# Two chunks behind a down projection, token tile by token tile

**Trace summary.** The page is one execution under the profiler, slowest core; times in us unless marked ns, Lnnn a source line. Parts: engine busy times, 40 slices in busy tenths (PEclk is TensorE's granted clock), DMA queues, the critical chain, the costliest instruction groups (busy, mean ns, idle before and its releaser), DMA issues.

```text
span 2036.1 us, 21471 instructions
## 1 busy us (share of the span) xinstructions
PE 1859.9 (91%) x8492; PEld 1459.7 (72%) x8492; DVE 1029.5 (51%) x1238; ACT 838.3 (41%) x1004; POOL 10.8 (1%) x25
## 2 busy tenths in 40 slices
PE   5998699987867999899999898999999998889999
PEld 3765567766636777788888666888888887668887
DVE  2626543435354544565455844554555456636543
ACT  3336433432333444354444433444444346335441
POOL 0000000000000000000000000000000000000000
PEclk8998999998877999999999758999999999559999
DMA  9652357756332565465555302655555555005651
GB/s 335 223 191 74 103 196 259 258 196 212 116 137 83 164 227 219 159 188 186 186 164 167 104 1 69 201 186 186 183 179 194 178 158 169 14 3 183 185 187 62
DMA packets 239597, 330.31 MB, mean 162 GB/s; under 512 B 11205, under 2 KB 192089, under 8 KB 239497
## 3 DMA queue, kind: packets, MB, share of 16 engines
q1 hardware_dynamic: 235872, 321.95, 47.7%
q10 hardware_dynamic: 2890, 5.39, 0.7%
q0 software_dynamic: 736, 1.60, 0.3%
HBM read 327.85 MB, written 1.05 MB: 162 GB/s over the span
## 4 chain that ended last, share of the span: by engine, by line
PE 79%; DVE 9%; DMA 4%; ACT 4%; issue 3%; SPq 1%; DVEq 0%; ACTq 0%
PE bank L395 15%; PE bank L397 15%; PE bank L396 15%; PE bank L672 7%; PE bank L673 6%; PE bank L675 6%; DVE lo L1649 2%; PE bank L419 2%; ACT hi L1093 2%; DMA raw<-in_ffn_w 2%; DMA raw<-in_od_pw_w 2%; PE bank L1000 1%; PE bank L736 1%; PE bank L978 1%; PE bank L914 1%
## 5 line engine op out<-in xcount | busy, mean ns | idle before, releaser
L1649 DVE TENSOR_TENSOR lo<-raw,hi 128x2048 fp32r<-128x2048 f32 x258 | 590.4, 2292 | 632.9 <-ACT hi L1093 632.8
L1093 ACT ACTIVATE hi<-raw 128x2048 fp32r<-128x2048 f32 x258 | 492.4, 1912 | 486.0 <-PE bank L397 176.6
L395 PE MATMUL bank<-hi,XTh 128*128 128x512 f32 (+1 forms) x1424 | 569.6, 400 | 10.1 <-DVE XTl L1676 10.1
L397 PE MATMUL bank<-hi,XTl 128*128 128x512 f32 (+1 forms) x1424 | 556.9, 391 | 0.0
L396 PE MATMUL bank<-lo,XTh 128*128 128x512 f32 (+1 forms) x1424 | 556.4, 391 | 0.0
L395 PEld LDWEIGHTS bank<-hi,XTh 128*128 128x128 f32 x1424 | 271.6, 191 | 79.2 <-issue 11.8
L397 PEld LDWEIGHTS bank<-hi,XTl 128*128 128x128 f32 x1424 | 270.5, 190 | 57.2
L396 PEld LDWEIGHTS bank<-lo,XTh 128*128 128x128 f32 x1424 | 271.7, 191 | 53.9 <-issue 1.3
L672 PE MATMUL bank<-hi,HTh 128*128 128x512 f32 x528 | 209.1, 396 | 13.8 <-DVE HTl L1676 8.5
L673 PE MATMUL bank<-lo,HTh 128*128 128x512 f32 x528 | 207.1, 392 | 0.0
L675 PE MATMUL bank<-hi,HTl 128*128 128x512 f32 x528 | 164.0, 392 | 0.0
(11 more groups left out here) (331 smaller groups left out, 1527.8 us busy)
## 6 DMA issues: line engine op xcount, KB each, us to landing
raw<-in_ffn_w_in SPq DMA_DIRECT2D x176, 512.0 KB, 4.8
raw<-in_ffn_w SPq DMA_DIRECT2D x132, 512.0 KB, 6.0
raw<-in_ada_w SPq DMA_DIRECT2D x96, 512.0 KB, 6.2
raw<-in_ffn_w_out SPq DMA_DIRECT2D x88, 512.0 KB, 3.8
raw<-in_w_mix_in SPq DMA_DIRECT2D x52, 512.0 KB, 4.7
raw<-in_od_pw_w SPq DMA_DIRECT2D x24, 512.0 KB, 6.4
raw<-in_ev_w_in SPq DMA_DIRECT2D x20, 512.0 KB, 5.9
raw<-in_w_mix_out SPq DMA_DIRECT2D x16, 512.0 KB, 3.9
```

Source lines behind the costliest of these rows:

```text
L395: pe.matmul(dst, xh, wh, start=start, stop=False)
L397: return pe.matmul(dst, xl, wh, start=False, stop=stop)
L1093: act.activation(hi[r][:, :], raw[g % RING][:, :], ACT.Copy).then_inc(*up("hi", d))
L1649: dve.tensor_tensor(lo[r][:, :], raw[g % RING][:, :], hi[r][:, :].bitcast(F32), ALU.subtract).then_inc(*up("lo", d))
```

**Starting point.**

| what | value |
|---|---|
| median of three runs | 2037.18 us |
| the profiled execution | 2037.4 us, its span 2036.1 us |
| TensorE matmuls busy | 1859.9 us, 91% of the span |
| VectorE, ScalarE busy | 51%, 41% |
| one `hi` of a slab on ScalarE (line 1093) | 1912 ns, x258 |
| one `lo` of a slab on VectorE (line 1649) | 2292 ns, x258 |
| one matmul of 512 columns (line 396) | 391 ns, x1424 |
| most that the DMA moved in a slice | 335 GB/s |
| median time to landing of half a slab, `in_ffn_w`, `in_ada_w` | 6.0 us, 6.2 us |

**Reference program.**

```python
x = x + mod_l[5] * swiglu(modulate(rmsnorm(x, ffn_norm_g[i]), mod_l[3], mod_l[4]), ...)   # first block
h = rms_norm(x, mix_norm[l]) @ w_mix_in[l]                                               # second block
x = x + y @ w_mix_out[l]
x = x + 0.5 * swiglu_2(rms_norm(x, ffn2_norm[l]), ffn2_w_in[l], ffn2_w_out[l])
...
mod_l = jnp.split((silu_c @ ada_w[i] + ada_b[i])[:, None, :], 6, axis=-1)                # "ada" quarters
log_f = jax.nn.log_sigmoid((f_logit + f_bias).astype(f32))                               # forget gate of a mixer
```

**Patch.**

`first_chunk` becomes `first_chunks(p, n, between)`: with `n` = 2, chunks 0 and 1 are multiplied for the first tile of tokens, then chunks 0 and 1 for the second; the transposes of the second tile stay behind the first half of chunk 0. The transposes of chunk 0's hidden rows (`turn_chunk(0)`) go between the last two halves. What stood between chunk 0 and chunk 1 (the first pair of `ada` quarters, `fox_z`, steps of `jobs`) now stands behind chunk 1. ScalarE and VectorE split slab `d+3` before the second tile's statistics and, on VectorE, right behind its residual. The convolution's stage (`p` = 1) keeps one chunk.

```diff
--- before.py
+++ after.py
@@ -697,29 +697,36 @@
                 products(nslab - 2, 1).then_inc(*up("used", d + nslab - 2))
                 products(nslab - 1, 1).then_inc(*up("used", d + nslab - 1))
 
-            def first_chunk(p):
+            def first_chunks(p, n, between=None):
 
                 d = first[f"up{p}"]
 
-                def products(half, t):
-                    r = (d + half) % RING
+                def products(c, half, t):
+                    r = (d + 2 * c + half) % RING
                     for k in range(4):
                         kk = 4 * half + k
-                        last = three(bank[t][:, :], XTh[:, kk, tok[t]], XTl[:, kk, tok[t]],
+                        last = three(bank[2 * c + t][:, :], XTh[:, kk, tok[t]], XTl[:, kk, tok[t]],
                                      hi[r][:, k * CH:(k + 1) * CH], lo[r][:, k * CH:(k + 1) * CH], kk == 0, kk == KD - 1)
                     return last
 
                 ready(d)
                 pe.wait_ge(*at("xt_hi", (p, 0, 1)))
                 pe.wait_ge(*at("xt_lo", (p, 0, 1)))
-                products(0, 0)
+                products(0, 0, 0)
                 turn(p, 1)
                 ready(d + 1)
-                products(1, 0)
+                products(0, 1, 0)
+                for c in range(1, n):
+                    for half in range(2):
+                        ready(d + 2 * c + half)
+                        products(c, half, 0)
                 pe.wait_ge(*at("xt_hi", (p, 1, 1)))
                 pe.wait_ge(*at("xt_lo", (p, 1, 1)))
-                products(0, 1).then_inc(*up("used", d))
-                products(1, 1).then_inc(*up("used", d + 1))
+                for c in range(n):
+                    products(c, 0, 1).then_inc(*up("used", d + 2 * c))
+                    if c:
+                        between()
+                    products(c, 1, 1).then_inc(*up("used", d + 2 * c + 1))
 
             def x_groups(c):
                 return [(bank[2 * (c % 2) + t], XTh, XTl, t) for t in range(T)]
@@ -761,10 +768,11 @@
                             pe.wait_ge(*at("row", ((0, 5, 1), (1, 0, 1), (1, 1, 1))[mod]))
                         ada_slab(l, mod, s, bank[7])
 
-                first_chunk(p)
+                first_chunks(p, 2, lambda: turn_chunk(0, bank[4]))
                 if p in SHIFTED:
                     ada_after(0)
-                for c in range(1, NC):
+                    ada_after(1)
+                for c in range(2, NC):
                     if c >= 2:
                         pe.wait_ge(*at("hidden", (f, c - 2, 1)))
                     half_chunk(d + 2 * c, 0, x_groups(c))
@@ -835,7 +843,7 @@
 
             d = first["up1"]
             pe.wait_ge(*at("mods", (1, 2, 0)))
-            first_chunk(1)
+            first_chunks(1, 1)
             pe.wait_ge(*at("tap_in", 4))
             pe.wait_ge(*at("xt_lo", (1, 1, 1)))
             for cs in range(2):
@@ -1035,17 +1043,18 @@
                 jobs = background([fox_decay(l), hgrn_decay(l)])
                 for c in range(6):
                     if c == 0:
-                        first_chunk(p)
+                        first_chunks(p, 2, lambda: None)
                         pe.wait_ge(*at("small2", (l, 2)))
                         for t in range(T):
                             for k in range(KD):
                                 last = pe.matmul(bank[7][:, t * FOX_H:(t + 1) * FOX_H], FULL[:, k, tok[t]], WF[:, k, :],
                                                  start=(k == 0), stop=(k == KD - 1))
                         last.then_inc(*up("fox_z", l))
+                    elif c == 1:
+                        jobs(1)
                     else:
-                        if c >= 2:
-                            pe.wait_ge(*at("um_act", (l, c - 2)))
-                            pe.wait_ge(*at("um_dve", (l, c - 2)))
+                        pe.wait_ge(*at("um_act", (l, c - 2)))
+                        pe.wait_ge(*at("um_dve", (l, c - 2)))
                         half_chunk(d + 2 * c, 0, x_groups(c))
                         jobs(1)
                         half_chunk(d + 2 * c + 1, 1, x_groups(c))
@@ -1348,12 +1357,15 @@
                     turn(p, 0)
                 split(d + nslab - 3 + RING)
                 split(d + nslab - 2 + RING)
+                if p < 9 and p != 1:
+                    split(d + nslab - 1 + RING)
                 rows(p, 1)
 
             def first_chunk(p):
                 d = first[f"up{p}"]
                 turn(p, 1)
-                split(d - 1 + RING)
+                if p == 1:
+                    split(d - 1 + RING)
                 if p not in SHIFTED:
                     for t in range(T):
                         act.activation(XN[:, t, :], X[:, t, :], ACT.Square,
@@ -1907,6 +1919,8 @@
 
             def rows(p, t):
                 residual(p, t)
+                if t == 1 and p < 9 and p != 1:
+                    split(first[f"up{p}"] - 1 + RING)
                 if p != 3 and p not in SHIFTED:
                     return
                 st = ST[:, 2 + t:3 + t] if p == 3 else ST[:, t:t + 1]
```

**Outcome.** Run time went up by 1.7%.

The kernel became slower: 2073.2 us (median of 4 runs, 2072.2 to 2076.5) against 2038.57 us, a ratio of 1.017 with a 95% interval of 1.0149 to 1.0191. The profiled execution after has a span of 2071.4 us; 2036.1 us was that of before.

What follows compares the result with a forecast made beforehand. TensorE was taken to bound the kernel, busy 91% of the span. Losses of 4 + 12 + 2 + 12 + 1 = 31 us were taken as 27, giving 2064 us, range 2046 to 2074; slower had a chance of 0.88.

Steps and rivals of the forecast that it cites:

- the three places of loss: First network and both mixers: places said to lose their cover, 4 + 12 + 2 us and twice 6 us.
- Almost nothing to gain: Down projections' ends: waits before the transposes stay, and the only XTl wait, 10.1 us, is hardly the nine boundaries'.
- First network, 18 us forecast: First feed-forward network: 4 us for late normalised rows, 12 for adjacent quarter pairs, 2 for slow matmuls.
- 4 us for normalised rows that come late: First network's start: slab d+3 lands some 6 us after issue, so the scale comes near 256.6 instead of 252.4.
- 12 us for the wait between two pairs of quarters: First network: three transfers of 1.05 MB take 9.4 us and ScalarE 2.5 us before the second pair's row.
- 2 us for slow matmuls: First network: matmuls after a wait take 0.63 us, not 0.39, adding 2 us.
- Mixers, twice 6 us forecast: Both mixers: small products move behind chunk 1; the logarithm's 10.5 us chain has 5.4 us cover; twice 6 us lost.
- the 5 estimated: Each mixer: 5 us lost because the logarithm's chain of about 10.5 us has a cover of 5.4 us.
- the 1 us put down: Each mixer: the slow clock raises the loss from 5 us to 6.
- Under 1 us each: The two other normalised boundaries: each loses under 1 us, entered in the sum as 1 us.
- the discount: Whole kernel: the summed loss of 31 us was taken as 27, since some transfers may land earlier.

**Why the prediction was right.**

The forecast was 2064 us, slower, and 2073.2 us were measured, inside the range of 2046 to 2074 but 0.8 us from its end. The direction and the three places of loss (the first network's start and the two mixers) were right; the sizes were not all, and that their sum came close is in part luck.

**The main cause.** The change puts work side by side on TensorE that had a chunk of products between it, and covers no wait that the kernel before had. TensorE then waits 12.79 us between two pairs of modulation quarters, for the row that ScalarE copies, and 4.8 and 3.4 us for the logarithm in the mixers. Shown by undoing each, one at a time: with the first pair of modulation quarters moved forward, and the two chunks kept, the first network's stage fell from 267.0 to 252.7 us (251.9 before) and the kernel from 2073.2 to 2058.65 us; with the products on the logarithm half a chunk later, the mixers' stages fell from 212.5 and 211.9 to 205.7 and 205.0 us (205.5 and 204.8 before), the kernel to 2061.16 us. By the stages these are 14.3 + 13.7 = 28.0 us of the 34.6 us that the medians differ by. No kernel undid both together. Of the rest, 2.4 us are in the third network and 2.5 in the stretch ahead of the change, which differs as much between executions.

**"Almost nothing to gain": right.** The only wait of a chunk's matmul for the low parts of the transposed rows (XTl), 10.1 us, was put down to another place than a boundary; the trace of the kernel before has it at 42.28 us, at the program's start. At the boundaries there was no wait for the second tile's columns to cover. The change's other part, slab `d+3` split ahead of the second tile's statistics, brought one: alone, with TensorE's order of before, it made the kernel 15.1 us slower, with a wait of 1.04 us at each of five boundaries. The second chunk took these away again, so the last three networks ended within 0.6 us of where they were (379.5 us for two and 189.7 for the last, against 378.9 and 189.7). What the second chunk is worth without the early split was not measured.

**First network, 18 us forecast: 15.1 measured.** The forecast had 4 us for normalised rows that come late, because slab `d+3` must land first, 12 us for the wait between two pairs of quarters that now follow each other, and 2 us for slow matmuls. TensorE's waits in that stage grew by 15.7 us, from 22.4 to 38.1. The slab was estimated to land 6 us after its issue and took 5.3; the second tile's rows were transposed 3.4 us later in the stage, and the wait for them grew by 5.0 us. The wait between the pairs was 12.79 us, near the 12, but the kernel before already waited 5.0 us for such rows in that stage, so the growth is 11.2 (16.2 after). With ScalarE's copy of the row put ahead of the split of a slab not yet landed, 5.4 us of the 12.79 were left, so the two parts of that term, refill and ScalarE's order, are both there. The 2 us of slow matmuls did not come on top: the second pair's 16 matmuls took 3.64 us in place of 1.92, but over the stage the matmuls were busy 228.8 us against 229.4 before. How much of the late rows the stage pays is open: with the quarters moved forward the rows still came as late, and the stage was 0.8 us longer than before.

**Mixers, twice 6 us forecast: 7.0 and 7.1 measured.** The forecast had a chain from the small products to the logarithm of 10.5 us, covered by 5.4 us of products. In the first mixer the chain took 10.4 us, from where VectorE took the small products up to the logarithm's end, TensorE had 5.6 us of work, and the wait for the logarithm was 4.8 us (3.4 in the second), near the 5 estimated. The slow matmuls around it cost more than the 1 us put down, at the second mixer 4.8 us of busy time (185.4 against 180.6). Moving only the small products ahead of the second tile left the kernel at 2075.72 us, since chunk 0, which VectorE takes first, then ended later.

**"Under 1 us each" for the two other boundaries with normalised rows: 0.3 us and 2.4.** The second network went from 209.3 to 209.6 us. The third, the first of the second block, went from 198.9 to 201.3 and was mis-sized. VectorE's split of 2.3 us, now ahead of the second tile's scale, delayed the rows by 0.6 us (4.85 us from the residual to the scaling in place of 4.28). The rest is slow matmuls, in two places. Behind the first tile's transposes, after a wait of 2.95 us in both kernels, the matmuls ran at full pace before and slow after, which cost 0.8 us; the first of the two lines is of the kernel before, the second of the changed one:

```profile
853.19 0.40 PE L672 MATMUL bank<-hi,HTh 128*128 128x512 f32 x1
```

```profile
871.46 0.63 PE L672 MATMUL bank<-hi,HTh 128*128 128x512 f32 x1
```

Behind the second tile's transposes they were slow in both, but longer after:

```profile
885.93 1.97 PE L655 MATMUL bank<-IDENT,X 128*128 128x128 f32 x8 [5.11 <-DVE X L1931]
...
888.55 0.63 PE L397 MATMUL bank<-hi,XTl 128*128 128x512 f32 x1
...
891.11 0.63 PE L397 MATMUL bank<-hi,XTl 128*128 128x512 f32 x1
```

Here the matmuls ran at 0.63 us until 891.1; before, after as long a wait (5.3 us), they were back at 0.45 us within 4 us of the transposes, which makes 1.0 us. The same 2.1 to 2.4 us stand in every kernel with the early split, the one without pairing too. That the early split causes all of it is not shown: the first slow stretch comes before any instruction of that stage that the change moved, and the kernel before has one trace.

**The step that failed** is the discount: the terms made 31 us, and 27 were taken "since some transfers may land earlier". None landed early enough to matter. The stages in which the change acts lost 32.7 us by the profiles (without the 2.5 of the stretch ahead of it), so the sum of the terms was off by under 2 us and the discount by 4. Behind that sum errors cancel: the first network was 3 us too high (mostly the slow matmuls that did not come on top), the mixers 2 us and the two other normalised boundaries 1.7 us too low.

On the slow matmuls: the profile's granted clock was 0.98 in the third network before and 0.97 after, and in the first network 0.95 and 0.93. The matmuls behind a wait start 0.43 us apart (six steps from 888.55 to 891.11), and 0.23 us later on (858.21 to 858.44 in the timeline of the kernel before): the levels of 1.2 and 2.4 GHz. The Trainium skill, "TensorE: Matmul & The Clock Gate", "Wait — 56ns, not 53.3ns?", has 426.7 and 215.7 ns from start to start for 512 columns at the two; the traces agree with the first, and measure 0.23 us for the second, which is the figure that counts here.

**What to carry to other kernels.**

Before two blocks of work are put together to cover a wait, check in the trace that the wait is there; here the engine it was meant for was not waiting, and what the old order had covered between the blocks lost its cover. Look for what was put between two blocks on purpose: each such item starts a chain on other engines (a refill, a copy, a logarithm), and where the products up to its use are shorter than that chain, TensorE waits for the difference (here 10.4 us of chain, 5.6 us of products, 4.8 us of wait). In an in-order queue, an instruction that can wait for a transfer must not stand ahead of one that another engine needs now.

**What the runs showed of the hardware.**

TensorE's clock also fell without a wait. In the kernel whose mixers do the forget gate's small products (32 matmuls of 8 columns) ahead of the second tile, the stretches of 5 us from there on are, by the profile's windows (us, PE busy, ..., granted clock, DMA share, GB/s):

```profile
1090.00:1095.00 5.00, 5.00 (x35) 4.96 (x34) 0.00 (x0) 0.00 (x0) 0.00 (x0) 0.75 0.00 0
...
1095.00:1100.00 5.00, 5.00 (x14) 3.90 (x14) 0.00 (x0) 0.10 (x1) 0.00 (x0) 0.57 0.00 0
```

The engine was busy 5.00 of 5.00 us in both, and was granted 0.75 and 0.57 of its clock; in the stretch ahead of the small products it was 1.00, and from 1100 on 1.00 again. What the engine did before the fall was the small products; behind them the matmuls of 512 columns start 0.43 us apart, the level of 1.2 GHz. The kernel before shows the same behind its small products at 1066.99: 0.68 from 1072 to 1077 with TensorE busy 5.00 us of 5.00. It is not so each time: in the changed kernel, with the same products at 1098.40, the stretches from 1098 to 1103 and from 1103 to 1108 both had 1.00.

The time for the same first stretch of the program differed by up to 5 us between executions (232.0 to 236.8), which sets how finely one profile can be read.
